# Layer C of a decoder step on one core: page numbers, the layout of turned pages, and when a cache is copied

## The chip, the core and the metric
The kernel runs on one core of one Trainium2 chip. The time is the device time of one execution in microseconds. It is given as the median of three runs before the change. Two levels of TensorE's clock appear in the profile, 1.2 and 2.4 GHz; the profile writes the granted clock as a share of the higher.

## The reference, cut to what matters
A two-layer decoder trunk is run for a prompt of 256 positions and for eight sample sequences of 8 new positions each with a past of 2048. The second layer (C) has three branches: compressed, selected and sliding. What the change touches is, for a sample sequence:

```python
cs_full = concat([cache_c_kv[page_table].reshape(8, 2048, 4, 2, 128), new rows])   # 16 pages of 128 rows a sequence
# compression of keys and of values: blocks of 32 rows that begin every 16 rows
ch = x[:, :n_ch * 16].reshape(b, n_ch, 16, 2, 128)
blocks = concat([ch[:, :-1], ch[:, 1:]], axis=2) + pos
h = silu(einsum('bnlgd,lde->bnge', blocks, w1) + b1)                   # 32 taps l, 127 blocks n, 2 heads g
k_cmp or v_cmp = einsum('bnge,ed->bngd', h, w2)
```

The new window caches of layer A are outputs too: for each group g with a window of 128, 512 or 2048 rows, `full[:, -window:]`, so all of the old cache but its first 8 rows is copied from input to output. It depends on no arithmetic.

## The kernel before, in words
The kernel is a row of seven blocks, each with its own program per engine and a barrier behind it. The fifth is `block_sample_c` (layer C for the eight sample sequences), the sixth `block_prompt_c` (layer C for the prompt), the seventh the output projection.

In `block_sample_c` every engine runs one body for sequence 0 and then a loop over sequences 1 to 7. In a sequence:

- SyncE (`load`) issues 16 page loads into `raw` (the rows that are compressed), the window `win`, 16 page loads into `sel` (the selected branch), and two loads of new values `vn` (`vnc` in the profile). A page is 128 rows of 512 floats, 256 KB. Its address comes from the page table: the table lies in SBUF as `pt`, and `values_load_multi_w_load_instructions` (L1581) reads the sequence's 16 numbers into SyncE's registers. Each quarter of `raw` and `sel` has one buffer, and SyncE waits until TensorE has used the last sequence's quarter (`turned` for `raw`, `pv_q` for `sel`).
- TensorE turns the 16 pages of `raw` (L1755, `turn`), ScalarE and VectorE evict them by turns into `xt` (L1669, `xtc` in the profile), TensorE runs 32 taps for keys and 32 for values over `xt` (L1803), and then turns and scores `win` and `sel`, softmaxes, turns the weights and multiplies by the values (L1788, L1790). `xt` is kept as [128, 4, 16, 128]: position n*16 + l stands at [l, n], so that each tap reads 127 neighbours.
- GpSimd fills `qc` with the sequence's queries and then issues one piece of the cache copy (`copy_kept`): the last quarter of group 2's window.

In `block_prompt_c` the sixteen heads are worked through one after another, with a bias table `tab` (`tpc`, 128 KB a head, two buffers) that SyncE loads for each. GpSimd issues the rest of the cache copies there, one pair each time a head's values are done (`pv_done`): one piece of group 2 and then group 0's eight (L2053), and beside them all eight of group 1 (L2057).

The order is written out by hand, engine by engine. DMAs of SyncE go in order of its program; what it waits for or computes in registers holds up all that follows.

Of the kernel before, what the change touches and what calls it, by code (L numbers as in the profile page):

```python
# [10 lines left out]
I32 = mybir.dt.int32  # L11
# [4 lines left out]
P = 128  # L16
D = 2048
NP = 256
NB, NQ = 8, 8
NS = NB * NQ  # L20
T = NP + NS
PAST = 2048
# [1481 lines left out]
def block_sample_c(nc, k):  # L1504
# [3 lines left out]

    with k.scope():
        k.compress = cmp = Compress(k)  # L1510
        pt = k.sb("pt", [1, NB * NPG], I32)
        raw = k.sb("raw", [P, NPG, 2 * CKV])
        sel = k.sb("sel", [P, NPG, 2 * CKV])
        win = k.sb("win", [P, WIN // P, 2 * CKV])
        xt = k.sb("xtc", [P, 4, CS, PAST // CS])
        qs = k.sb("qsc", [P, CH, NS])
        kn = k.sb("knc", [P, 2, CG, NS])
        vn = k.sb("vnc", [NQ, 2, CKV])
# [47 lines left out]
        with nc.Block() as block:  # L1566
            @block.sync
            def _(sp):
                sp.dma_start(pt[:, :], k.page_table.rearrange("b n -> (b n)").unsqueeze(0)).then_inc(pt_in, 16)
                cmp.sync(sp)  # L1570
                for i in range(4):
                    sp.dma_start(qs[:, 4 * i:4 * i + 4, :], k.z2[i * 512:(i + 1) * 512, NP:T].rearrange("(h d) t -> d h t", d=HD)).then_inc(small_in, 16)
                for i, c in enumerate((C_KS, C_KW)):
                    sp.dma_start(kn[:, i, :, :], k.z2[c:c + CKV, NP:T].rearrange("(g d) t -> d g t", d=HD)).then_inc(small_in, 16)
                sp.dma_start(ov[:, :], k.c_overlap).then_inc(small_in, 16)
                sp.dma_start(hs[:, :], k.c_hsum).then_inc(small_in, 16)

                sp.wait_ge(pt_in, 16)

                def load(b, first=False):  # L1580
                    _, numbers = nc.values_load_multi_w_load_instructions(  # L1581
                        pt[0:1, bass.ds(b * NPG, NPG)], engines=[mybir.EngineType.SP], min_val=0, max_val=k.cache_c_kv.shape[0] - 1)

                    def pages(dst, sems, lo, hi, frees, free_at):
                        for pg in range(NPG):
                            n = pg * NPIECE // NPG
                            if not first and pg % (NPG // NPIECE) == 0:
                                sp.wait_ge(frees, free_at(n))
                                settle(sp, k)
                            sp.dma_start(dst[:, pg, :], k.cache_c_kv[bass.ds(numbers[pg], 1)].rearrange("a t c g d -> (a t) (c g d)")[:, lo:hi]  # L1590
                                         ).then_inc(sems[n], 16)


                    pages(raw, raw_in, 0, 2 * CKV, turned, lambda n: b * NT - NT + NPG // NPIECE * (n + 1))
                    if not first:
                        sp.wait_ge(pv_q, b * 6 - 5)
                    sp.dma_start(win[:, :, :], k.cache_c_win[bass.ds(b, 1)].rearrange("a (r p) c g d -> p (a r) (c g d)", p=P)).then_inc(win_in, 16)
                    pages(sel, sel_in, 2 * CKV, 4 * CKV, pv_q, lambda n: b * 6 - 6 + (2 + n))
                    if not first:
                        sp.wait_ge(pv_q, b * 6)  # L1600
                    sp.dma_start(vn[:, 0, :], k.kv2[bass.ds(b * NQ + NP, NQ), 3 * CKV:4 * CKV]).then_inc(vn_in, 16)
                    sp.dma_start(vn[:, 1, :], k.kv2[bass.ds(b * NQ + NP, NQ), 5 * CKV:6 * CKV]).then_inc(vn_in, 16)

                load(0, True)
                with sp.Fori(1, NB) as b:
                    load(b)
                sp.wait_ge(o_ready, NB)
                sp.dma_start(k.mt[:, NP:T].rearrange("(h d) t -> d h t", d=HD), ot[:, :, :]).then_inc(o_stored, 16)
                sp.wait_ge(o_stored, 16)

            @block.gpsimd
            def _(pool):
# [32 lines left out]
                def copy_kept(b):  # L1645

                    row = 2 * NH * HD
                    keep = (GROUPS[2][0] - NQ) // 4
                    dst, src = (a.rearrange("b t a h d -> b (t a h d)")[bass.ds(b, 1), (lo + 3 * keep) * row:(lo + 4 * keep) * row]
                                .rearrange("b (m n) -> (b m) n", m=816) for a, lo in ((k.out_a_s[2], 0), (k.cache_a[2], NQ)))  # L1650
                    pool.dma_start(dst, src).then_inc(copied, 16)

                fill_q(0)
                copy_kept(0)
                with pool.Fori(1, NB) as b:
                    fill_q(b)
                    copy_kept(b)
                pool.wait_ge(copied, 16 * NB)
                pool.wait_ge(rows_out, 16 * n)

            def evac(eng, b, q, copy, sem):

                eng.wait_ge(turned, b * NT + (q + 1))
                bank = xb[q % 2]
                if q < TW:


                    nq = P // CS
                    copy(xt[:, :, :, q * nq:(q + 1) * nq], bank[:, :].rearrange("p (c n l) -> p c l n", c=4, l=CS)).then_inc(sem, 1)  # L1669
                elif q < TP:  # L1670
                    if q >= TW + 2:
                        eng.wait_ge(score_q, b * 10 + (q - TW - 1))
                    copy(ktt[:, q % 2, :, :], bank[:, :].rearrange("p (c n) -> p c n", c=4)).then_inc(sem, 1)
                else:
                    if q >= TP + 2:
                        eng.wait_ge(pv_q, b * 6 + (q - TP - 1))
                    if q < TP + 5:
                        copy(ptt[:, q % 2, :, :], bank[:, :].rearrange("p (c n) -> p c n", c=4)).then_inc(sem, 1)
                    else:
                        copy(ptt[0:NQ, q % 2, 0:2, :], bank[0:NQ, 0:2 * P].rearrange("p (c n) -> p c n", c=2)).then_inc(sem, 1)  # L1680
# [38 lines left out]
            def _(pe):  # L1719
# [73 lines left out]
                def one(b):  # L1793
                    for q in range(TW):
                        turn(b, q)
                    for i in range(2):
# [2 lines left out]
                            pe.wait_ge(evac_d, b * (NT // 2) + TW // 2)  # L1799
                            wait(pe, o_ready, b * 1)  # L1800
                        for l in range(CB):
                            n0 = l // CS
                            ins = pe.matmul((hb, m2)[i][:, 0:CG * NCS], cmp.w1[:, i, l, :],  # L1803
                                            xt[:, 2 * i:2 * i + 2, l % CS, n0:n0 + NCS], start=(l == 0), stop=(l == CB - 1))
                        ins.then_inc(h_done, 1)
                    turn(b, TW)
                    turn(b, TW + 1)
# [155 lines left out]
def block_prompt_c(nc, k):  # L1963
# [4 lines left out]
    with k.scope():  # L1968
# [50 lines left out]
        with nc.Block() as block:  # L2019
# [25 lines left out]
            def _(pool):  # L2045
                for g in range(CG):
                    pool.dma_start(q_all[:, g, :, :], k.z2[g * CHG * HD:(g + 1) * CHG * HD, 0:NP].rearrange("(j d) t -> d j t", d=HD)).then_inc(q_in, 16)

                row = 2 * NH * HD
                keep = GROUPS[1][0] - NQ  # L2050
                for n, p in enumerate(k.cache_pieces[23:]):
                    pool.wait_ge(pv_done, n + 3)
                    pool.dma_start(*p).then_inc(copied, 16)  # L2053
                    if n < NB:
                        dst, src = (a[n].rearrange("t a h d -> (t a h d)")[lo * row:(lo + keep) * row].rearrange("(m n) -> m n", m=2 * keep)
                                    for a, lo in ((k.out_a_s[1], 0), (k.cache_a[1], NQ)))
                        pool.dma_start(dst, src).then_inc(copied, 16)  # L2057
                pool.wait_ge(copied, 16 * (len(k.cache_pieces[23:]) + NB))

            @block.scalar  # L2060
            def _(act):
# [300 lines left out]
```

## Time and profile before

| | before |
|---|---|
| median of three runs | 3088.37 us (3084.26 to 3088.8) |
| profiled execution | 3088.37 us, span 3086.8 us |
| TensorE busy in matmuls | 2529.7 us, 82% |
| VectorE busy | 1302.1 us, 42% |
| ScalarE busy | 732.9 us, 24% |
| mean granted clock of TensorE | 0.881 |
| moved by DMA | 686.40 MB, mean 222 GB/s |

The span is the time between the first and the last event of the profile; the run has 1.6 us around it. Busy shares are means over stages that have different limits, so they say little about one of them. The sample part of layer C runs from about 2013 to 2670 us of the span and the prompt part from there to about 2920.

### The profile page before, as it was taken

The numbers are of one execution on the slowest core, as the hardware profiler recorded it, in microseconds if no ns is written. First come the engines' busy times: TensorE is split into PE (matmuls) and PEld (weight loads), VectorE is DVE, ScalarE is ACT, GpSimd is POOL, SyncE is SP. The second block draws the span as 40 slices with busy tenths as digits, with TensorE's granted clock in tenths as the row PEclk, the third lists the DMA queues.
The fourth block names the chain that finished last, engine by engine and source line by source line (L and its number), as shares of the span: only waits on it lengthen the run. The fifth ranks groups of instructions, "written<-read, shape, count | busy, mean of one in ns | idle before, by whom it ended". The sixth has DMA issues, their size and how long they took to land. (4 is left out here: it accounts for less than half of the span.)

```text
span 3086.8 us, 48648 instructions
## 1 busy us (share of the span) xinstructions
PE 2529.7 (82%) x18609; PEld 2313.8 (75%) x18609; DVE 1302.1 (42%) x2405; ACT 732.9 (24%) x1077; POOL 137.9 (4%) x308
## 2 busy tenths in 40 slices
PE   6899999899984779666969899198888888765497
PEld 3899999898983667556969899187777777754397
DVE  2436899352641233234332274013333333242455
ACT  1323333331331222112223333001111111121231
POOL 1000000000005000000000000300000000000000
PEclk8999999999996899757969999679999999765799
DMA  4566788553988999537617956765555553169362
GB/s 148 197 201 228 278 328 320 196 171 138 331 290 312 379 400 396 207 110 252 239 56 275 340 171 234 215 249 177 177 177 177 177 177 122 59 218 335 121 241 75
DMA packets 260268, 686.40 MB, mean 222 GB/s; under 512 B 31782, under 2 KB 83791, under 8 KB 256525
## 3 DMA queue, kind: packets, MB, share of 16 engines
q1 hardware_dynamic: 216430, 420.10, 39.3%
q0 software_dynamic: 17312, 229.03, 20.8%
q10 hardware_dynamic: 26400, 35.46, 3.1%
q8 instruction: 94, 1.54, 0.2%
q14 instruction: 32, 0.26, 0.0%
HBM read 631.32 MB, written 250.80 MB: 286 GB/s over the span
## 5 line engine op out<-in xcount | busy, mean ns | idle before, releaser
L392 DVE TENSOR_TENSOR w_lo<-w,w_hi 128x2048 fp32r<-128x2048 f32 x180 | 410.4, 2287 | 421.3 <-ACT w_hi L333 400.4
L304 PE MATMUL zb<-xh,w_hi 128*128 128x320 f32 x1664 | 494.4, 311 | 33.1 <-ACT w_hi L329 20.7
L333 ACT CAST w_hi<-w 128x2048 fp32r<-128x2048 f32 x176 | 335.6, 1909 | 727.5 <-PE zb L304 221.5
L304 PE MATMUL zb<-xT_lo,w_hi 128*128 128x320 f32 x1664 | 492.3, 310 | 0.0
L304 PEld LDWEIGHTS zb<-xh,w_hi 128*128 128x128 f32 x1664 | 315.8, 190 | 34.3 <-ACT w_hi L329 20.8
L304 PEld LDWEIGHTS zb<-xT_lo,w_hi 128*128 128x128 f32 x1664 | 314.0, 189 | 0.2
L310 PE MATMUL zb<-xh,w_lo 128*128 128x320 f32 x1664 | 266.1, 312 | 17.0 <-DVE w_lo L392 17.0
L310 PEld LDWEIGHTS zb<-xh,w_lo 128*128 128x128 f32 x1664 | 252.8, 191 | 18.0 <-DVE w_lo L392 18.0
L304 PE MATMUL zc<-xh,w_hi 128*128 128x320 f32 x704 | 210.6, 313 | 21.3 <-ACT w_hi L333 14.1
L304 PE MATMUL zc<-xn_lo,w_hi 128*128 128x320 f32 x704 | 210.0, 313 | 0.0
L972 PE MATMUL kps<-ident,ka 128*128 128x128 f32 x832 | 122.7, 294 | 59.0 <-DMA ka<-in_cache_a_kv 43.5
L972 PEld LDWEIGHTS kps<-ident,ka 128*128 128x128 f32 x832 | 97.2, 150 | 80.3 <-DMA ka<-in_cache_a_kv 41.6
L304 PEld LDWEIGHTS zc<-xh,w_hi 128*128 128x128 f32 x704 | 134.7, 191 | 21.7 <-ACT w_hi L333 14.3
L941 DVE COPY ktt<-kps 128x512 f32<-128x512 f32 x104 | 71.5, 691 | 168.0 <-PE kps L972 144.9
L304 PEld LDWEIGHTS zc<-xn_lo,w_hi 128*128 128x128 f32 x704 | 134.6, 191 | 0.0
L1803 PE MATMUL hb<-xtc,cmp_w 128*128 128x254 f32 x512 | 111.6, 379 | 6.7 <-issue 5.8
L941 ACT COPY ktt<-kps 128x512 f32<-128x512 f32 x104 | 60.8, 584 | 218.1 <-PE kps L972 218.1
L1803 PEld LDWEIGHTS hb<-xtc,cmp_w 128*128 128x128 f32 x512 | 96.6, 190 | 20.3 <-issue 8.4
L1803 PE MATMUL m<-xtc,cmp_w 128*128 128x254 f32 x512 | 111.0, 377 | 0.0
L310 PE MATMUL zc<-xh,w_lo 128*128 128x320 f32 x704 | 110.3, 308 | 0.0
L1803 PEld LDWEIGHTS m<-xtc,cmp_w 128*128 128x128 f32 x512 | 97.3, 190 | 12.3
L310 PEld LDWEIGHTS zc<-xh,w_lo 128*128 128x128 f32 x704 | 105.1, 188 | 0.0
(352 smaller groups left out, 3836.4 us busy)
## 6 DMA issues: line engine op xcount, KB each, us to landing
out<-in_cache_a_kv POOLq DMA_DIRECT2D x32, 4080.0 KB, 16.2
w<-in_w_in_even SPq DMA_DIRECT2D x104, 1024.0 KB, 6.0
ka<-in_cache_a_kv SPq DMA_DIRECT2D x24, 2048.0 KB, 17.0
va<-in_cache_a_kv SPq DMA_DIRECT2D x24, 2048.0 KB, 19.2
w<-in_w_in_odd SPq DMA_DIRECT2D x44, 1024.0 KB, 6.2
raw<-in_cache_c_kv SPq DMA_DIRECT2D x128, 256.0 KB, 5.5
sel<-in_cache_c_kv SPq DMA_DIRECT2D x128, 256.0 KB, 5.4
out<-in_cache_a_kv POOLq DMA_DIRECT2D x8, 4032.0 KB, 39.1
```

What stands on the lines that cost most here:

```text
L304: ins = pe.matmul(self.banks[c][:, 0:T], self.hi[:, q % 2, j, c * P:(c + 1) * P], x[:, q * self.kq + j, :], start=(q == 0 and j == 0 and m ...
L310: ins = pe.matmul(self.banks[c][:, 0:T], self.lo[:, q, j, c * P:(c + 1) * P], self.xh[:, q * self.kq + j, :], start=False, stop=(q == self ...
L333: act.copy(self.hi[:, q % 2, :, :], self.wt[:, q % 4, :, :]).then_inc(self.hi_ready, 1)
L392: dve.tensor_tensor(self.lo[:, q, :, :], self.wt[:, q, :, :], self.hi[:, q % 2, :, :], ALU.subtract).then_inc(self.lo_ready, 1)
L941: copy(ktt[:, buf, :], kps[buf][:, :]).then_inc(sem, 1)
L972: ins = pe.transpose(bank[:, j * P:(j + 1) * P], kt[g][:, r, h * HD:(h + 1) * HD], k.ident[:, :])
L1803: ins = pe.matmul((hb, m2)[i][:, 0:CG * NCS], cmp.w1[:, i, l, :], xt[:, 2 * i:2 * i + 2, l % CS, n0:n0 + NCS], start=(l == 0), stop=(l == ...
```

## The change
Three things are changed.

1. The page table no longer goes to SBUF. For each page, just ahead of its DMA, SyncE reads one number from the table in DRAM with `value_load`.
2. `xt` is [128, 4, 2048], in the order of positions. The eviction is a plain copy. A tap reads every sixteenth position.
3. Group 1's copy moves from the prompt block to the sample block: `copy_kept` issues two copies per sequence.

```diff
-        pt = k.sb("pt", [1, NB * NPG], I32)
-        xt = k.sb("xtc", [P, 4, CS, PAST // CS])
+        xt = k.sb("xtc", [P, 4, PAST])
...
-                sp.dma_start(pt[:, :], k.page_table.rearrange("b n -> (b n)").unsqueeze(0)).then_inc(pt_in, 16)
...
-                sp.wait_ge(pt_in, 16)
-
                 def load(b, first=False):
-                    _, numbers = nc.values_load_multi_w_load_instructions(
-                        pt[0:1, bass.ds(b * NPG, NPG)], engines=[mybir.EngineType.SP], min_val=0, max_val=k.cache_c_kv.shape[0] - 1)
-
                     def pages(dst, sems, lo, hi, frees, free_at):
                         for pg in range(NPG):
                             n = pg * NPIECE // NPG
                             if not first and pg % (NPG // NPIECE) == 0:
                                 sp.wait_ge(frees, free_at(n))
                                 settle(sp, k)
-                            sp.dma_start(dst[:, pg, :], k.cache_c_kv[bass.ds(numbers[pg], 1)].rearrange("a t c g d -> (a t) (c g d)")[:, lo:hi]
+                            page = sp.value_load(k.page_table[bass.ds(b, 1), pg:pg + 1], min_val=0, max_val=k.cache_c_kv.shape[0] - 1)
+                            sp.dma_start(dst[:, pg, :], k.cache_c_kv[bass.ds(page, 1)].rearrange("a t c g d -> (a t) (c g d)")[:, lo:hi]
                                          ).then_inc(sems[n], 16)
...
                 def copy_kept(b):
                     row = 2 * NH * HD
-                    keep = (GROUPS[2][0] - NQ) // 4
...
-                    pool.dma_start(dst, src).then_inc(copied, 16)
+                    for g, part, parts, m in ((1, 0, 1, 2 * (GROUPS[1][0] - NQ)), (2, 3, 4, 816)):
+                        keep = (GROUPS[g][0] - NQ) // parts
...
+                        pool.dma_start(dst, src).then_inc(copied, 16)
...
-                    nq = P // CS
-                    copy(xt[:, :, :, q * nq:(q + 1) * nq], bank[:, :].rearrange("p (c n l) -> p c l n", c=4, l=CS)).then_inc(sem, 1)
+                    copy(xt[:, :, q * P:(q + 1) * P], bank[:, :].rearrange("p (c n) -> p c n", c=4)).then_inc(sem, 1)
...
-                            n0 = l // CS
                             ins = pe.matmul((hb, m2)[i][:, 0:CG * NCS], cmp.w1[:, i, l, :],
-                                            xt[:, 2 * i:2 * i + 2, l % CS, n0:n0 + NCS], start=(l == 0), stop=(l == CB - 1))
+                                            xt[:, 2 * i:2 * i + 2, l:l + CS * (NCS - 1) + 1:CS], start=(l == 0), stop=(l == CB - 1))
...
                 for n, p in enumerate(k.cache_pieces[23:]):
                     pool.wait_ge(pv_done, n + 3)
                     pool.dma_start(*p).then_inc(copied, 16)
-                    if n < NB:
-                        dst, src = (a[n].rearrange("t a h d -> (t a h d)")[lo * row:(lo + keep) * row].rearrange("(m n) -> m n", m=2 * keep)
-                                    for a, lo in ((k.out_a_s[1], 0), (k.cache_a[1], NQ)))
-                        pool.dma_start(dst, src).then_inc(copied, 16)
```

SyncE at the head of the loop over sequences 1 to 7 of `block_sample_c`, before (`pt` is the page table in SBUF; ISA rows are operations on registers):

```order
L1581 TENSOR_LOAD pt
L1581 ISA x32
L1588 ISA
L1590 ISA
L1590 DMA raw<-in_cache_c_kv 128x512
L1590 ISA
L1590 DMA raw<-in_cache_c_kv 128x512
```

The same place after (`in_page_table_ptr` holds the table's address, `in_page_table` is the table in DRAM):

```order
L1583 TENSOR_LOAD in_page_table_ptr
L1583 ISA
L1583 REGISTER_ALU
L1583 TENSOR_LOAD in_page_table
L1583 ISA x2
L1584 ISA
L1584 DMA raw<-in_cache_c_kv 128x512
L1583 TENSOR_LOAD in_page_table_ptr
```

One load of 16 numbers ahead of the loop body has become two loads of two words and one word ahead of each of the 32 pages.

GpSimd in the same loop and in the prompt block, before (64x16320 is a piece of group 2, 64x16128 is group 1, 16x15360 is group 0):

```order
L1651 DMA out<-in_cache_a_kv 64x16320
L1655 REGISTER_ALU
L1655 COMPARE_AND_BRANCH
L1566 UNCONDITIONAL_BRANCH
L2259 ISA
L2044 UNCONDITIONAL_BRANCH
L2047 DMA qpa_c<-z 128x8x256 x2
L2053 DMA out<-in_cache_a_kv 64x16320
L2057 DMA out<-in_cache_a_kv 64x16128
L2053 DMA out<-in_cache_a_kv 16x15360
L2057 DMA out<-in_cache_a_kv 64x16128
```

And after:

```order
L1646 DMA out<-in_cache_a_kv 64x16128
L1646 ISA
L1646 DMA out<-in_cache_a_kv 64x16320
L1650 REGISTER_ALU
L1650 COMPARE_AND_BRANCH
L1565 UNCONDITIONAL_BRANCH
L2246 ISA
L2037 UNCONDITIONAL_BRANCH
L2040 DMA qpa_c<-z 128x8x256 x2
L2044 DMA out<-in_cache_a_kv 64x16320
L2044 DMA out<-in_cache_a_kv 16x15360 x8
```

Group 1's eight copies have left the prompt block; each stands ahead of group 2's piece in its sequence of the sample block.

## Rows read from the trace of the kernel before

**Rows 1.** The page, busy share of DMA in 40 slices of 77 us.

```profile
DMA  4566788553988999537617956765555553169362
```

**Rows 2.** Stretches: length, busy PE, PEld, DVE, ACT, POOL; clock, DMA share, GB/s.

```profile
2133.00:2214.00 81.00, 71.75 (x414) 61.66 (x413) 28.80 (x63) 14.18 (x30) 0.98 (x3) 0.96 0.50 173
2820.00:2840.00 20.00, 10.09 (x36) 8.04 (x36) 5.64 (x29) 3.07 (x14) 0.98 (x2) 0.56 1.00 333
2880.00:2900.00 20.00, 15.37 (x104) 12.50 (x104) 15.71 (x84) 9.20 (x42) 0.00 (x0) 1.00 0.04 13
```

**Rows 3.** TensorE in order of time, sequences 1 and 7: start, length, what.

```profile
2132.08 13.95 PE L1803 MATMUL hb<-xtc,cmp_w 128*128 128x254 f32 x64 [0.83 <-issue]
...
2159.56 1.04 PE L1755 MATMUL xb<-ident,win 128*128 128x128 f32 x8
...
2162.22 0.60 PE L1755 MATMUL xb<-ident,sel 128*128 128x128 f32 x4
...
2174.31 0.63 PE L1755 MATMUL xb<-ident,sel 128*128 128x128 f32 x4
...
2605.32 13.95 PE L1803 MATMUL hb<-xtc,cmp_w 128*128 128x254 f32 x64 [0.83 <-issue]
...
2646.08 0.60 PE L1755 MATMUL xb<-ident,sel 128*128 128x128 f32 x4
...
2669.50 0.45 PE L1850 MATMUL m<-ident,orowc 128*128 128x128 f32 x1 [2.43 <-DVE orowc L1952]
```

**Rows 4.** SyncE's queue in order of time: its first pages, and a sequence.

```profile
2020.14 9.88 SPq L1590 DMA_DIRECT2D raw<-in_cache_c_kv  x16
...
2121.33 0.34 SPq L1601 DMA_DIRECT2D vnc<-kv  x1
...
2128.33 9.44 SPq L1590 DMA_DIRECT2D raw<-in_cache_c_kv  x16
2180.25 0.38 SPq L1597 DMA_DIRECT2D win<-in_cache_c_win  x1
2188.33 12.14 SPq L1590 DMA_DIRECT2D sel<-in_cache_c_kv  x16
```

**Rows 5.** Waits of the prompt loop: total, times, longest.

```profile
DVE scp L2200 <- DMA tpc<-toe_c: 82.2, 6, 15.8
```

**Rows 6.** TensorE in order of time, first scores of four heads.

```profile
2744.17 0.39 PE L2111 MATMUL spc<-kcp,qpc 128*128 128x15 f32 x2 [2.11 <-DVE qpc L2165]
...
2869.39 0.60 PE L2111 MATMUL spc<-kcp,qpc 128*128 128x15 f32 x2 [13.08 <-DVE qpc L2165]
...
2883.77 0.39 PE L2111 MATMUL spc<-kcp,qpc 128*128 128x15 f32 x2 [1.79 <-DVE qpc L2165]
...
2890.63 0.39 PE L2111 MATMUL spc<-kcp,qpc 128*128 128x15 f32 x2 [1.41 <-DVE qpc L2165]
```

**Rows 7.** The page, DMA issues: count, KB each, us to landing.

```profile
out<-in_cache_a_kv POOLq DMA_DIRECT2D x8, 4032.0 KB, 39.1
```

**Rows 8.** Line 1590, page loads: ns least/median/most, and us to landing.

```profile
L1590 SPq FUSED_REGOPS  x256: 37/37/42, 2020.0 to 2594.5; - x128
...
DMA to landing us min/median/max: 2.6/5.5/14.4
```

**Rows 9.** Lines 1669, 1673 and 2092: ns least/median/most, first and last start.

```profile
L1669 DVE COPY xtc<-xb x64: 690/691/693, 2041.5 to 2604.5; 128x512 f32<-128x512 f32 x64
...
L1673 DVE COPY kttc<-xb x40: 677/681/693, 2081.4 to 2648.3; 128x512 f32<-128x512 f32 x40
...
L2092 PE MATMUL spc<-xkp,cmp_w x64: 398/399/400, 2693.5 to 2706.9; 128*128 128x30 f32 x64
```

**Rows 10.** Line 1581, page numbers: ns least/median/most, first and last start.

```profile
L1581 SPq FUSED_REGOPS  x128: 147/147/185, 2015.9 to 2523.7; - x128
...
L1581 SPq TENSOR_LOAD <-pt x8: 1140/1148/1190, 2014.6 to 2518.6; - x8
```

More of the change, by code:

```diff
@@ L1647, in copy_kept @@
                     row = 2 * NH * HD
-                    keep = (GROUPS[2][0] - NQ) // 4
-                    dst, src = (a.rearrange("b t a h d -> b (t a h d)")[bass.ds(b, 1), (lo + 3 * keep) * row:(lo + 4 * keep) * row]
-                                .rearrange("b (m n) -> (b m) n", m=816) for a, lo in ((k.out_a_s[2], 0), (k.cache_a[2], NQ)))
-                    pool.dma_start(dst, src).then_inc(copied, 16)
+                    for g, part, parts, m in ((1, 0, 1, 2 * (GROUPS[1][0] - NQ)), (2, 3, 4, 816)):
+                        keep = (GROUPS[g][0] - NQ) // parts
+                        dst, src = (a.rearrange("b t a h d -> b (t a h d)")[bass.ds(b, 1), (lo + part * keep) * row:(lo + (part + 1) * keep) * row]
+                                    .rearrange("b (m n) -> (b m) n", m=m) for a, lo in ((k.out_a_s[g], 0), (k.cache_a[g], NQ)))
+                        pool.dma_start(dst, src).then_inc(copied, 16)
                 fill_q(0)
@@ L1657, in _ @@
                     copy_kept(b)
-                pool.wait_ge(copied, 16 * NB)
+                pool.wait_ge(copied, 2 * 16 * NB)
                 pool.wait_ge(rows_out, 16 * n)
@@ L2047, in _ @@
                     pool.dma_start(q_all[:, g, :, :], k.z2[g * CHG * HD:(g + 1) * CHG * HD, 0:NP].rearrange("(j d) t -> d j t", d=HD)).then_inc(q_in, 16)
-                row = 2 * NH * HD
-                keep = GROUPS[1][0] - NQ
                 for n, p in enumerate(k.cache_pieces[23:]):
@@ L2053, in _ @@
                     pool.dma_start(*p).then_inc(copied, 16)
-                    if n < NB:
-                        dst, src = (a[n].rearrange("t a h d -> (t a h d)")[lo * row:(lo + keep) * row].rearrange("(m n) -> m n", m=2 * keep)
-                                    for a, lo in ((k.out_a_s[1], 0), (k.cache_a[1], NQ)))
-                        pool.dma_start(dst, src).then_inc(copied, 16)
-                pool.wait_ge(copied, 16 * (len(k.cache_pieces[23:]) + NB))
+                pool.wait_ge(copied, 16 * len(k.cache_pieces[23:]))
             @block.scalar
```

## The prediction

> **What bounds the kernel now.** I read in this order: the DMA row of the page, the granted clock and DMA share by stretch, the waits of the prompt part of layer C, then the order of time of TensorE and of SyncE's queue in one sequence of the sample part. The DMA row [rows 1] shows two nearly even plateaus: about half busy in slices 27 to 33 (the sample loop over eight sequences), and full at slices 35 to 37 (the prompt loop over sixteen heads). The stretches say it closer [rows 2]: a sample stretch has TensorE busy 71.75 of 81 us at clock 0.96 with DMA at 0.50; a prompt stretch has DMA at 1.00 with 333 GB/s and TensorE busy 10.09 of 20 us; the same prompt loop a little later, with DMA at 0.04, has TensorE busy 15.37 of 20.
>
> So the sample loop is bound by TensorE's own chain. The tap matmuls of the compression start at 2132.08 in sequence 1 and at 2605.32 in sequence 7 [rows 3]: 473.24 / 6 = 78.9 us a sequence, of which the taps take 27.5 (2132.08 to the turn of `win` at 2159.56). SyncE's queue is far from this: 16 pages in 9.44 us, and then it sits until a buffer comes free [rows 4]. The prompt loop is bound by DMA for six heads: VectorE waits 82.2 us in 6 times for the 128 KB bias table `tpc` [rows 5], which stands behind the copies that GpSimd issued. Head starts on TensorE run from 2744.17 to 2869.39 over these six, 20.9 us each, and 6.86 us from 2883.77 to 2890.63 without that traffic [rows 6].
>
> **Moved copies.** Eight copies of 4032 KB, 39.1 us to landing [rows 7], leave the prompt loop, 33.0 MB, which is 99 us of DMA at 333 GB/s [rows 2]. What is left there is one 4080 KB piece and eight of 960 KB, 3 us of DMA for each head of 6.86 us. The six slow heads then take 6 x 6.86 = 41.2 us in place of 125.2: a gain of 84.0; I keep 82 (the wait row), because the 4080 KB piece still stands ahead of one table load. Less than nothing is excluded, since the traffic only shrinks; more than 84 is too, since nothing else waits for DMA there. In the sample loop each sequence moves 4.13 MB more, 12.4 us at 333 GB/s in a loop whose DMA is half idle [rows 2]. They are issued just before the next `sel` pages, which go out from 2188.33 and are first wanted at 2162.22 + 78.9 = 2241.1 [rows 3, 4]: 53 us of room for pages that land in a median of 5.5 us [rows 8]. I take 0, and 99 us as the upper end.
>
> **Layout of the turned pages.** The eviction loses its reordering. With it, VectorE takes 691 ns; the plain one of `kttc`, of the same size, takes 681 [rows 9]: I take 0 (8 x 8 x 10 ns = 0.6 us, on an engine that is waited for only in part). The tap matmuls now read columns 64 bytes apart. The only row with such a read is the prompt's, 30 columns instead of 254, at clock half: 64 instructions between 2693.5 and 2706.9, 213 ns each [rows 9], the same pitch as the 254 columns have now (27.5 us / 128 = 215 ns). At 30 columns the weight load hides the read, so that row allows anything from the present 0.84 ns a column to 7.1 ns, that is 0 to +1,640 us over eight sequences (27.5 x 8 x 7.45). I take 0 for it alone, by the eviction, which today reads exactly this step out of PSUM and loses 1.5%; a doubling (+27.5 us a sequence) is a rival below, and in the forecast it would lie beside something longer.
> The Trainium skill, "SBUF — State Buffer", section "The DMA port swizzle", says that SBUF delivers full rate only if at least two accesses in a row fall in one 16-byte line, which these columns never do. No row here shows what TensorE pays for it; by that rule the taps would slow down, and the doubling below is what it would mean.
>
> **Page numbers.** This decides. Before, SyncE reads 16 numbers with one TENSOR_LOAD per sequence, 1,148 ns [rows 10], and checks them (first check 2015.9, first page 2020.14, so 0.26 us a number [rows 4, 10]). After, the order shows for every one of the 32 pages of a sequence two dependent TENSOR_LOADs (the table's address, two words, and then the number, one word, out of DRAM), two more register operations, the same checks, and then the DMA. The page needs the number and the number needs the address: nothing of it overlaps on SyncE. Per page:
> - the page's own issue today, 9.44 / 16 = 0.59 us [rows 4]
> - the check, 0.26
> - two register operations, 37 ns each [rows 8] and about as much between: 0.16 (estimate)
> - two loads. No row shows a load of one word from DRAM. Below, it could cost next to nothing (1,148 / 16 = 72 ns a word); above, DRAM under the load of sixteen busy DMA engines could take far longer than SBUF: an end of 2.3 us, twice the row. The nearest row is the whole load, 1.15 us; with fewer words I take 1.10, and 0.03 between.
>
> Sum: 0.59 + 0.26 + 0.16 + 2 x 1.13 = 3.27 us; 32 pages are 104.6, and with `win` (0.38) and `vnc` (0.34, twice) and gaps (0.3) a sequence costs SyncE 106.0 us, against TensorE's 78.9. SyncE then never waits for a buffer: the first `sel` pages are free some 72 us after their load began (52.3 for sixteen, 5.5 to land, 14.0 from the last turn, 2174.31, to the release, 2188.33 [rows 3, 4]), and SyncE comes back to them after 106. It issues from 2014.6 [rows 10] to 2014.6 + 8 x 106.0 = 2862.6, the last page some 1 us before that. It lands 5.5 us later [rows 8], and from the turn of the last piece, 2646.08, to the last turn, 2669.50 [rows 3], the tail is 23.4 us: 2890.5 instead of 2669.5, +221 us. Of the waits, what stands behind a slow page on SyncE is every later page, `win` and `vnc`; TensorE waits for all of them.
>
> Net: 221 - 82 = +139 us. The profiled execution took 3088.37 us (its span 3086.8 and 1.6 around it), which is also the median of the three runs, 3084.26 to 3088.8: 3088 + 139 = 3227 us.
>
> How steep this is: each 0.1 us on a load is 0.2 x 32 x 8 = 51 us. SyncE stops being the bound at 2.42 us a page (77.5 / 32), a load of 0.68 us; and the whole change is worth nothing where SyncE's last page lands so that the loop ends 82 us later, 8 x 88.6 us, 2.73 us a page, a load of 0.83 us.
> The Trainium skill, "DMA: Bandwidth & Descriptors", section "Latency and other measured facts", gives a register load a floor of about 600 ns, and HBM 0.2 us on average but 2 us at high load. By the floor a page would take 2.27 us and the queue would be hidden, which is the first rival; by its high load the forecast is too low. The row of 1,148 ns lies between and is for sixteen words of SBUF.
>
> **The rivals.**
> 1. Faster: single-word loads are short (0.68 us or less) and the strided read is free. SyncE stays hidden but for the start, where its first 16 pages take 16 x 2.27 = 36 us at a load of 0.6 instead of 9.9, and the first sequence starts its taps about 6 us late. 3088 - 82 + 6 = 3012 us. For it: one word is less than sixteen. Against it: two dependent round trips per page, and DMA at half load beside them. It decides below a load of 0.83 us.
> 2. Only the read is slow: loads short, taps at twice the time, TensorE's sequence 78.9 + 27.5 = 106.4 us. 3088 + 8 x 27.5 - 82 = 3226 us. For it: every column has a step of 64 bytes. Against it: the eviction's 691 to 681 ns, and the prompt's matmuls, which show no loss but could not.
> 3. The copies cost in the sample loop what they give in the prompt loop, with loads and read free: 3088 + 99 - 82 = 3105 us. Against it: half of the DMA time is idle there.
> 4. Both slow: the two bounds are 106.0 and 106.4 us and lie beside one another, so this is the forecast, a few us later.
>
> **How the numbers follow.** Forecast (SyncE bound, with or without a slower read) 0.50; rival 1, 0.21; rival 2, 0.24; rival 3, 0.05. The forecast's own range goes with the load: 0.83 us gives 3088, 1.3 us gives 3330; above that lie some 0.15 in all (a load over 1.3, or taps slower than twice), which I leave out. The range that takes in rival 1 is 3005 to 3345. A difference of under 0.2% (6 us) can't be told from none here. Faster: 0.21 of rival 1. Same: 0.02, a load close to 0.83. Slower: the rest, 0.77.
>
> **What would show it.** Right: TENSOR_LOAD rows 512 times (two for each of 256 pages) near 1.1 us; page issues 3.3 us apart without a pause in the sample loop; TensorE waiting for `raw` and `sel`; sequences 106 us apart; the prompt loop some 82 us shorter, with the wait for `tpc` gone. Wrong: pages 2.4 us apart or less (rival 1 or 2, told apart by the pitch of the tap matmuls, 215 or 430 ns), or waits for `tpc` that stay.

## The result, and the profile after

The changed kernel takes 3279.59 us (median of 4 runs, 3275.68 to 3285.91) against 3086.32 us for the kernel before (4 runs on the same chip, 3064.2 to 3088.8). The ratio is 1.0645, 95% interval 1.0592 to 1.0699: slower by 193 us. The profiled execution took 3270.58 us, its span is 3268.9, and TensorE's mean granted clock is 0.894 (before: 0.881), so a lower clock isn't the cause. 3227 us were forecast.

The page of the changed kernel: busy share of DMA in 40 slices, two groups of instructions, and two DMA issues (count, KB each, us to landing).

```profile
DMA  5566897537889996384387667355435544513272
...
L1796 PE MATMUL hb<-xtc,cmp_w 128*128 128x254 f32 x512 | 221.3, 606 | 6.7 <-issue 3.3
L1796 PE MATMUL m<-xtc,cmp_w 128*128 128x254 f32 x512 | 220.6, 605 | 0.0
...
raw<-in_cache_c_kv SPq DMA_DIRECT2D x128, 256.0 KB, 2.6
...
out<-in_cache_a_kv POOLq DMA_DIRECT2D x8, 4032.0 KB, 15.3
```

The full plateau of the prompt loop [rows 1] is gone. The copies of 4032 KB land in 15.3 us instead of 39.1 [rows 7]. But the sample block, still at about half load, is longer, and the 1024 tap matmuls are busy for 442 us where they had 223.

Cut into parts (us from the start of the span, of the two profiled executions):

| part | before | after | difference |
|---|---|---|---|
| up to the sample block's first matmul, not touched | 2011.5 | 1989.0 | -22.5 |
| sample block up to its last turn | 658.0 | 932.2 | +274.2 |
| first turn to last scores of the prompt block | 218.5 | 145.0 | -73.5 |
| the rest | | | +3.9 |
| sum | | | +182.1 |

The first row has the same instructions in both kernels, and runs of the kernel before lie up to 42 us apart (3062.1 to 3103.75 over all chips, 33 us on one of them), so nothing says that it is an effect of the change. About 15 of the 22 us arise between 1283 and 1423 us. The stretch 1300 to 1350, before and after (length, busy PE, PEld, DVE, ACT, POOL, clock, DMA share, GB/s):

```profile
1300.00:1350.00 50.00, 34.17 (x123) 27.38 (x121) 19.52 (x56) 6.26 (x15) 0.00 (x0) 0.56 0.44 130
...
1300.00:1350.00 50.00, 31.71 (x153) 26.09 (x154) 21.76 (x60) 6.22 (x15) 0.00 (x0) 0.78 0.44 130
```

TensorE's granted clock was 0.56 there before and 0.78 after; what made it differ isn't shown. What the change does is the two rows below the first: +274.2 and -73.5.

**The sample block.** TensorE in order of time in sequence 1, the start of sequence 2, and sequence 7: start, length, what, and in brackets the idle time before it.

```profile
2165.87 1.06 PE L1749 MATMUL xb<-ident,raw 128*128 128x128 f32 x8 [0.93 <-DMA raw<-in_cache_c_kv]
...
2169.20 27.62 PE L1796 MATMUL hb<-xtc,cmp_w 128*128 128x254 f32 x64 [0.83 <-ACT xtc L1663]
2196.65 27.58 PE L1796 MATMUL m<-xtc,cmp_w 128*128 128x254 f32 x64
2224.05 1.05 PE L1749 MATMUL xb<-ident,win 128*128 128x128 f32 x8
...
2276.32 27.62 PE L1796 MATMUL hb<-xtc,cmp_w 128*128 128x254 f32 x64 [0.83 <-ACT xtc L1663]
...
2827.25 27.62 PE L1796 MATMUL hb<-xtc,cmp_w 128*128 128x254 f32 x64 [0.83 <-issue]
```

64 taps take 27.62 us instead of 13.95 [rows 3]: 429 ns each instead of 215. The taps of sequences 1 and 7 are (2827.25 - 2169.20) / 6 = 109.7 us apart; over all eight sequences the mean is 109.3 (107.1 to 112.5), before 78.9. SyncE's queue in the same stretch:

```profile
2101.18 53.36 SPq L1584 DMA_DIRECT2D raw<-in_cache_c_kv  x16
2154.80 0.39 SPq L1591 DMA_DIRECT2D win<-in_cache_c_win  x1
2164.43 39.25 SPq L1584 DMA_DIRECT2D sel<-in_cache_c_kv  x16
...
2204.75 0.28 SPq L1596 DMA_DIRECT2D vnc<-kv  x1
2210.16 56.74 SPq L1584 DMA_DIRECT2D raw<-in_cache_c_kv  x16
```

Sixteen pages of `raw` take 53 to 57 us here and up to 60 in later sequences, where they took 9.44 [rows 4], and the queue starts again 109 us later. In steady state it waits for no buffer: even the 9.2 us between `win` and the first page of `sel` are reads, 6.87 us for the address and 1.22 for the number, and of the 5.1 us between `vnc` and the next `raw` page 2.6 pass between the loop's branch and the next instruction (0.2 in the kernel before) and 1.6 in two reads. TensorE waits for it: the turns of `raw` (L1749) lose 45.6 us in 12 waits for the DMA, 30.0 of it in the first sequence. Sample and prompt stretch (length, busy PE, PEld, DVE, ACT, POOL, clock, DMA share, GB/s):

```profile
2169.00:2276.00 107.00, 97.68 (x404) 62.14 (x404) 28.69 (x64) 14.17 (x30) 1.48 (x4) 0.97 0.49 165
...
2933.00:3078.00 145.00, 126.69 (x644) 107.86 (x644) 82.60 (x433) 46.59 (x210) 4.47 (x9) 0.72 0.34 113
```

Here the busy share misleads: TensorE is busy 97.68 of 107 us, and its clock is high. Yet both bounds stand at about that length. TensorE has some 106 us of work, 27.5 of them a loss inside its own matmuls, and SyncE hands out a sequence every 109.

**The number reads** (ns least/median/most, first and last start), of the whole execution, then of the stretch 2134 to 2165 that begins with the issue of the two cache copies, then of 2165 to 2205:

```profile
L1583 SPq TENSOR_LOAD <-in_page_table_ptr x256: 835/1218/7454, 1996.2 to 2863.0; - x128
L1583 SPq TENSOR_LOAD <-in_page_table x256: 447/459/4089, 1997.4 to 2864.5; - x128
...
L1583 SPq TENSOR_LOAD <-in_page_table_ptr x5: 1034/4242/7430, 2134.6 to 2164.8; - x5
L1583 SPq TENSOR_LOAD <-in_page_table x4: 447/1364/2266, 2135.9 to 2162.4; - x4
...
L1583 SPq TENSOR_LOAD <-in_page_table_ptr x15: 956/1102/1527, 2164.8 to 2201.3; - x15
L1583 SPq TENSOR_LOAD <-in_page_table x15: 447/450/502, 2166.5 to 2202.4; - x15
```

The medians look harmless, 1.22 + 0.46 us. The means are 1.56 and 0.67, because of the few reads that fall behind a cache copy: most address reads take 4 to 7.5 us there, number reads some 2. Over the whole block, within 26 us of a copy's issue the address read takes 4.77 us on average and otherwise 1.18; the number read 2.23 and otherwise 0.50.

**The prompt loop.** The one wait for the table that is left:

```profile
DVE scp L2187 <- DMA tpc<-toe_c: 3.2, 1, 3.2
```

It was 82.2 us in 6 times [rows 5]. Heads are 5.8 to 10.1 us long, where six of them had taken 20.9 on average [rows 6].

### The profile page after: what moved, and what is told of

It reads as the page before. It is cut to its first block and busy times, and to the rows that moved or that the text cites. A ratio compares the mean times of both kernels' runs of the same rounds, so it can differ in the third digit from the quotient of the medians.

```text
span 3268.9 us, 49787 instructions
## 1 busy us (share of the span) xinstructions
PE 2742.4 (84%) x18609; PEld 2328.9 (71%) x18609; DVE 1302.6 (40%) x2405; ACT 733.8 (22%) x1077; POOL 138.2 (4%) x308
## 5 line engine op out<-in xcount | busy, mean ns | idle before, releaser
L1796 PE MATMUL hb<-xtc,cmp_w 128*128 128x254 f32 x512 | 221.3, 606 | 6.7 <-issue 3.3
L1796 PE MATMUL m<-xtc,cmp_w 128*128 128x254 f32 x512 | 220.6, 605 | 0.0
L1796 PEld LDWEIGHTS hb<-xtc,cmp_w 128*128 128x128 f32 x512 | 108.5, 213 | 115.5 <-issue 107.3
L1796 PEld LDWEIGHTS m<-xtc,cmp_w 128*128 128x128 f32 x512 | 105.5, 206 | 113.7 <-issue 113.7
L1749 PE MATMUL xb<-ident,raw 128*128 128x128 f32 x512 | 95.6, 348 | 54.6 <-DMA raw<-in_cache_c_kv 45.6
L1749 PEld LDWEIGHTS xb<-ident,raw 128*128 128x128 f32 x512 | 73.6, 177 | 75.8 <-issue 51.2
## 6 DMA issues: line engine op xcount, KB each, us to landing
out<-in_cache_a_kv POOLq DMA_DIRECT2D x8, 4032.0 KB, 15.3
```

The costliest lines, as they stand in the source:

```text
L1749: ins = pe.transpose(xb[q % 2][:, j * P:(j + 1) * P], src[j], k.ident[:, :])
```

## The experiments

### Each part alone, and layout with copies

The parts alone are the hunks of the change's diff, put into the kernel before one by one; in short:

```diff
 # pages alone
+                            page = sp.value_load(k.page_table[bass.ds(b, 1), pg:pg + 1], ...)
 # layout alone
+        xt = k.sb("xtc", [P, 4, PAST])
+                    copy(xt[:, :, q * P:(q + 1) * P], bank[:, :].rearrange("p (c n) -> p c n", c=4))...
+                                            xt[:, 2 * i:2 * i + 2, l:l + CS * (NCS - 1) + 1:CS], ...)
 # copies alone
+                    for g, part, parts, m in ((1, 0, 1, 2 * (GROUPS[1][0] - NQ)), (2, 3, 4, 816)):
...
-                    if n < NB:
```

> The kernel before with the page numbers alone changed (one read from DRAM ahead of each page). Theory A, each part has its own price and the queue of SyncE was near the bound: the changed kernel's queue needs 53.4 us for 16 raw pages, 39.3 for 16 sel pages and some 3 for the rest, 96 us a sequence, against TensorE's 78.9, so this kernel becomes bound by SyncE: sequences 90 to 96 us apart, 3086 + 30 at the start + 7 x 11 to 17 = 3195 to 3235 us. Rival B, the read alone bounds and the number loads are dear only because they stand beside two copies a sequence: pages at 2.4 us or less, sequences 79 us apart, about 3110 us.

> The kernel before with the layout of the turned pages alone changed (plain eviction, taps read every sixteenth position). Both theories: the tap matmul has a pitch of 0.430 in place of 0.215 us, and nothing hides it: 3086 + 8 x 27.5 = 3306 us, sequences 106.4 us apart. If the eviction's simpler form gave something back, less than that; if the slow read needs the other traffic, the pitch falls.

> The kernel before with group 1's copies alone moved to the sample block. Theory A: the prompt loop loses the 74 us that it loses in the changed kernel, and the sample loop stays at 78.9 us a sequence: 3012 us. Rival C: the copies cost something in the sample loop (a part of the 54 us that the changed kernel's sample block has beyond eight doubled taps), sequences 80 to 82 us apart: 3025 to 3045 us.

> The changed kernel with the page numbers as before (from SBUF, sixteen at a time): layout and copies changed. Theory A: the 54 us of the sample block beyond the doubled taps are the page numbers' (31 of them before the first taps), so this kernel is at 3086 + 220 - 74 = 3232 us and sequences are 106.4 us apart. Rival C, they are the copies': it stays at 3260 to 3280 us.

Against 3095.95 us for the kernel before on the same chip:

| kernel | us | ratio | interval | us between sequences |
|---|---|---|---|---|
| pages alone | 3265.18 | 1.0554 | 1.0525 to 1.0583 | 101.5 |
| layout alone | 3301.55 | 1.0679 | 1.0632 to 1.0726 | 106.5 |
| copies alone | 3013.18 | 0.9734 | 0.9714 to 0.9754 | 79.4 |
| layout and copies | 3231.75 | 1.0454 | 1.0426 to 1.0481 | 106.3 |

Pages alone: SyncE's queue, the turns of the last `raw` pages of a sequence on TensorE, the taps behind them, and the stretch of the first half of these taps (clock, DMA share and GB/s at its end).

```profile
2108.04 50.32 SPq L1584 DMA_DIRECT2D raw<-in_cache_c_kv  x16
2163.58 39.12 SPq L1584 DMA_DIRECT2D sel<-in_cache_c_kv  x16
...
2252.06 3.45 PE L1749 MATMUL xb<-ident,raw 128*128 128x128 f32 x16 [7.03 <-DMA raw<-in_cache_c_kv]
2263.42 3.84 PE L1749 MATMUL xb<-ident,raw 128*128 128x128 f32 x16 [7.91 <-DMA raw<-in_cache_c_kv]
2268.09 15.89 PE L1797 MATMUL hb<-xtc,cmp_w 128*128 128x254 f32 x64 [0.83 <-issue]
...
2268.10:2284.00 15.90, 15.90 (x65) 13.79 (x66) 0.00 (x0) 0.00 (x0) 0.00 (x0) 0.88 0.31 99
```

TensorE runs dry before each piece of `raw`, 114.2 us in 19 waits from 2133 to 2700. The page reads alone make SyncE the bound. (The taps take 15.89 us in place of 13.95 because the granted clock was 0.88 behind these waits; with SyncE as the bound that should cost little.) The kernel is slower than either theory said, 101.5 us a sequence and 3265 us against 90 to 96 and 3195 to 3235: the sum of 96 us had left out what lies between the groups of pages. Here 50.3 + 39.1 us are groups and some 12 us lie between them, of which 2.5 to 2.8 at the loop's branch.

Layout alone: TensorE.

```profile
2150.79 27.62 PE L1801 MATMUL hb<-xtc,cmp_w 128*128 128x254 f32 x64 [0.83 <-issue]
2178.24 27.58 PE L1801 MATMUL m<-xtc,cmp_w 128*128 128x254 f32 x64
```

With the numbers read as before, the taps take twice their time and the whole chain moves by it: 106.5 - 78.9 = 27.6 us a sequence. 8 x 27.5 = 220 were expected. The medians differ by 206; in the profile the sample block is 879.4 us long instead of 658.0, so 221 in the block itself.

The copies alone gain 83 us, with sequences 79.4 us apart: in that kernel the sample loop does take them for almost nothing. They do slow the `sel` pages, whose sixteen issues were 12.14 us [rows 4]:

```profile
2187.98 23.22 SPq L1590 DMA_DIRECT2D sel<-in_cache_c_kv  x16
```

A page of `sel` lands after 9.9 us instead of 5.4 (medians). Both fit into the room that it has there. Layout and copies came out at the expected 3232 us, in part by luck: the separate effects as measured on this chip, 206 and -83, give 3219. The two blocks do add up, with 877.2 us of sample block (879.4 with layout alone) and the prompt block as short as with the copies alone (142.9 and 142.5 us); where the 13 us arise isn't shown. Rival C, the copies as the cause of the 54 us, is out.

### What a number read costs

```diff
 # one word for each page, from the table in SBUF
+                            page = sp.value_load(pt[0:1, bass.ds(b * NPG + pg, 1)], ...)
 # four reads from DRAM, then four pages
+                            if pg % 4 == 0:
+                                four = [sp.value_load(k.page_table[bass.ds(b, 1), pg + i:pg + i + 1], ...) for i in range(4)]
+                            page = four[pg % 4]
 # sixteen numbers at once, from DRAM
-                        pt[0:1, bass.ds(b * NPG, NPG)], ...)
+                        k.page_table[bass.ds(b, 1), 0:NPG], ...)
```

> The kernel before, with each page's number read singly ahead of its DMA, but out of the table in SBUF: one load of one word, no load of an address. In the kernel with the number reads from DRAM the address load has a median of 1.23 us and the number load 0.47. Theory D, a load is dear because it stands right behind a DMA issue on SyncE and cheap otherwise, wherever it reads: this single load takes about 1.1 us (as the sixteen words did, which also stood behind DMA issues), a page takes 0.6 + 0.26 + 0.1 + 1.15 = 2.1 us, 68 us a sequence, hidden: 3095 + 10 at the start = about 3105 us. Rival E, the address load is dear because of where it reads and a load out of SBUF costs by its words: 0.1 to 0.5 us, 1.1 to 1.4 us a page, and the same total within 0.2%.

> The page numbers from DRAM as in the changed kernel (all else as before), but the eight loads of four pages stand together ahead of the four DMAs. The number of loads is the same, 512. Theory D, an address load is dear only behind a DMA issue: three of four then fall to about 0.5 us, a page takes some 0.55 us less, 2.1 to 2.6 us, 75 to 83 us a sequence, and the kernel comes to 3110 to 3150 us. Rival E, it is dear by where it reads: the address loads keep their median of 1.2 us, sequences stay 101 us apart, 3265 us.

> The kernel before with the sixteen numbers of a sequence read at once as before, but out of DRAM: one address load and one load of sixteen words per sequence. One word out of DRAM takes 0.46 us, two take 0.85, one word out of SBUF 0.27 and sixteen 1.15. If a load costs by its words, 0.38 us each, sixteen take 0.46 + 15 x 0.38 = 6.2 us, and the kernel stays at its time (a sequence of SyncE's queue gets 6 us longer and has 30 free): within 0.3% of before. If the words go out together, the load takes 0.5 to 1.5 us and the time is the same. So the time does not tell, the row does; either way the price of the change's page numbers is the count of 512 loads, not DRAM as such.

One word for each page from SBUF, then four reads ahead of four pages, then sixteen numbers at once from DRAM:

```profile
L1587 SPq TENSOR_LOAD <-pt x256: 262/268/485, 2010.5 to 2598.3; - x128
```

```profile
L1584 SPq TENSOR_LOAD <-in_page_table_ptr x256: 833/846/5826, 2010.6 to 2781.5; - x128
L1584 SPq TENSOR_LOAD <-in_page_table x256: 450/463/3047, 2011.7 to 2782.4; - x128
```

```profile
L1577 SPq TENSOR_LOAD <-in_page_table_ptr x8: 1190/1354/1737, 2013.2 to 2517.5; - x8
L1577 SPq TENSOR_LOAD <-in_page_table x8: 1708/1729/1953, 2014.4 to 2519.3; - x8
```

- From SBUF the kernel is as fast as before: 3086.84 against 3082.07 us, 1.0008 (0.998 to 1.0036). Reading page by page alone isn't the fault; it has to be from DRAM. Rival E was right: a word of SBUF takes 0.27 us also right behind a DMA issue.
- Four reads ahead of four pages: 3234.25, 1.0496 (1.0461 to 1.0532), sequences 97.9 us apart. The address read takes 0.85 us behind another read and about 1.23 behind a DMA issue. Neither theory was right: D wanted 3110 to 3150 us, E 3265. The pages within a group look cheaper (31.47 us for sixteen `sel` pages instead of 39.1), but the first four numbers are now read ahead of the first page:

```profile
2152.79 0.39 SPq L1594 DMA_DIRECT2D win<-in_cache_c_win  x1
2163.78 31.47 SPq L1587 DMA_DIRECT2D sel<-in_cache_c_kv  x16
```

  10.6 us pass between the two rows, 4.6 with pages alone (2158.63 + 0.39 to 2163.58). Over a sequence grouping saves (101.5 - 97.9) / 32 = 0.11 us a page and leaves SyncE the bound.
- Sixteen numbers at once from DRAM: 3090.28 against 3092.32, 0.9989 (0.997 to 1.0008). One address and one read of sixteen words cost 3.1 us a sequence in place of 1.15, and that vanishes. A further word costs (1729 - 459) / 15 = 85 ns; a further read costs SyncE a round trip with an address in front. So DRAM alone isn't the fault either; a read from DRAM for every page is.

### Pages with copies

```diff
 # the changed kernel with the layout as before
-        xt = k.sb("xtc", [P, 4, PAST])
+        xt = k.sb("xtc", [P, 4, CS, PAST // CS])
 # pages alone, and no cache copy in the sample block
-                copy_kept(0)
-                    copy_kept(b)
```

> The changed kernel with the layout as before: page numbers and copies changed. Theory A (two bounds side by side, the later one counts): SyncE needs 16 raw pages at 3.9 us and 16 sel pages at 2.6 beside two copies a sequence, 104 us, plus 4 to 6 for the rest and the wait for the sel buffers, about 108 us a sequence; the sample block then is about as long as with the doubled taps (932 us), the prompt loop 74 us shorter: 3245 to 3275 us. Rival, the copies do not slow the number loads: sequences at 101.5 us as with one copy, 3086 + 170 - 83 = 3175 us.

> The page numbers from DRAM as in the changed kernel, all else as before, and no cache copy at all in the sample loop (the last quarter of group 2's window is left out of the outputs). With one copy a sequence a raw page took 3.3 us and a sel page 2.65, sequences 101.5 us apart; with two copies 3.95 and 2.65, and 110.2. Theory C2, an outstanding copy is what makes number loads slow (address loads of 4.2 us in the stretch after two copies were issued, 1.1 us after it): without a copy raw pages take about 2.65 us like sel pages, none of the loads passes 3 us by much, and sequences are 2 x 16 x 2.65 + 3 = 88 us apart: 3265 - 7 x 13 = 3165 to 3180 us. Rival, raw pages are slow by themselves (by the loads and evictions of TensorE's turn that run beside them): 3.3 us and about 3260 us.

Pages with copies: 3267.65 against 3092.32, 1.0570 (1.0538 to 1.0602). SyncE's queue, and TensorE before the taps:

```profile
2174.38 39.14 SPq L1584 DMA_DIRECT2D sel<-in_cache_c_kv  x16
2220.00 60.71 SPq L1584 DMA_DIRECT2D raw<-in_cache_c_kv  x16
...
2271.75 3.58 PE L1750 MATMUL xb<-ident,raw 128*128 128x128 f32 x16 [7.21 <-DMA raw<-in_cache_c_kv]
2283.08 3.84 PE L1750 MATMUL xb<-ident,raw 128*128 128x128 f32 x16 [7.75 <-DMA raw<-in_cache_c_kv]
```

Pages without any copy beside them (the last quarter of group 2's window isn't copied at all): 3195.37 against 3094.52, 1.0331 (1.0298 to 1.0364).

```profile
2196.34 42.03 SPq L1584 DMA_DIRECT2D raw<-in_cache_c_kv  x16
L1583 SPq TENSOR_LOAD <-in_page_table_ptr x256: 880/1142/2980, 2013.6 to 2744.5; - x128
```

With the number of copies a sequence as the only thing that changes, the three kernels (this one, pages alone, pages with copies) form a row:

| copies in a sequence | one `raw` page, us | one `sel` page, us | longest address read, us | us between sequences |
|---|---|---|---|---|
| none | 2.71 | 2.66 | 3.0 | 92.4 |
| one (4080 KB) | 3.32 | 2.66 | 6.8 | 101.5 |
| two (and 4032 KB) | 3.93 | 2.64 | 8.1 | 110.2 |

Only `raw` pages get slower, and they are the ones whose reads fall behind the copies' issue. `sel` pages come later and stay at 2.64 to 2.66. So it is the reads that the copies slow. The kernel without copies lay 15 us above the 3165 to 3180 that had been expected for it: its sequences are 92.4 us apart, not 88. 16 x (2.71 + 2.66) = 85.9 of them are pages; the rest lies between the groups of pages (4.2 us from the end of `win`'s issue to the first `sel` page, and 2.5 to 2.8 at the loop's branch), which I had put too low.

### How the loss of the taps goes with the step

Only the tap matmuls' reads are changed, on top of layout alone. They read other positions than the block they belong to, so the compressed keys and values are other ones; the work is the same.

```diff
-                                            xt[:, 2 * i:2 * i + 2, l:l + CS * (NCS - 1) + 1:CS], ...
+                                            xt[:, 2 * i:2 * i + 2, l:l + (2, 4)[i] * (NCS - 1) + 1:(2, 4)[i]], ...
```

The second kernel has (3, 8) in place of (2, 4).

> Changed layout, numbers and copies as before, but the taps for keys read with a step of 2 positions (8 bytes) and those for values with a step of 4 (16 bytes), so they read other positions than the reference wants. The pitch of a tap instruction is 215 ns with neighbours and 429 with a step of 16. Theory F, what counts is whether two reads in a row share 16 bytes: step 2 stays at 215 ns, step 4 takes 429. Rival G, any step other than one costs: both at 429. Rival H, the loss grows with the step: step 2 and 4 in between.

> As the kernel with steps 2 and 4, but keys' taps read with a step of 3 positions (12 bytes) and values' with 8 (32 bytes); other positions than the reference wants. Measured: step 1 215 ns an instruction, step 2 227, step 4 449, step 16 429. Theory F, the loss comes where two reads in a row no longer share 16 bytes: with step 3 a pair shares them in one case of four, so about 1.75 times, 380 ns, and step 8 the full double, 430 to 450. Rival, the loss comes only at a step of 16 bytes and more: step 3 at about 230.

The two groups of 64 taps, first with steps 2 and 4, then with steps 3 and 8:

```profile
2239.39 14.70 PE L1801 MATMUL hb<-xtc,cmp_w 128*128 128x254 f32 x64 [0.83 <-issue]
2253.92 28.93 PE L1801 MATMUL m<-xtc,cmp_w 128*128 128x254 f32 x64
```

```profile
2249.12 21.82 PE L1801 MATMUL hb<-xtc,cmp_w 128*128 128x254 f32 x64 [0.83 <-issue]
2270.77 29.48 PE L1801 MATMUL m<-xtc,cmp_w 128*128 128x254 f32 x64
```

| step in floats (bytes) | 1 (4) | 2 (8) | 3 (12) | 4 (16) | 8 (32) | 16 (64) |
|---|---|---|---|---|---|---|
| ns a matmul of 254 columns | 215 | 227 | 338 | 449 | 458 | 429 |

Step 2 is nearly free, step 4 costs all that there is to lose, and nothing grows beyond. All these groups ran at a granted clock of 1.00. Theory F holds in kind, but its 380 ns for step 3 were too many. What fits is the number of 16-byte lines that the 254 columns touch: about 254, 190 and 127 lines at steps 4, 3 and 2 take 449, 338 and 227 ns, that is 1.77 to 1.79 ns a line, and with neighbours the columns themselves are the limit (215 / 254 = 0.85 ns each). Why step 16 takes 429 ns and not 449 isn't shown. The runs as a whole took 3222.09 and 3267.0 us (one execution each).

### All the copies in the sample block

```diff
+                    for g, part, parts, m in ((0, 0, 1, 2 * (GROUPS[0][0] - NQ)), (1, 0, 1, 2 * (GROUPS[1][0] - NQ)), (2, 3, 4, 816)):
...
-                for n, p in enumerate(k.cache_pieces[23:]):
```

> The kernel before with every cache copy of the prompt block moved to the sample block: group 1 and group 0 of each sequence beside the piece of group 2, and the last piece of group 2 behind the loop. Moving group 1 alone gave 3013 against 3096 us, with heads of 10.7 and 9.6 us left where the others take 7. If those two heads are the rest of the DMA wait, this gives another 6 us: about 3007 us. If the sample loop begins to wait for its pages (its sequences were 79.5 us apart with two copies), it is 3013 or more.

The kernel before with all of the prompt block's copies moved, group 0's and the last 4080 KB piece too: 3002.38 against 3082.07, 0.9741 (0.9713 to 0.9769). Its prompt stretch:

```profile
2681.00:2817.00 136.00, 112.53 (x637) 96.08 (x638) 81.23 (x429) 45.15 (x207) 0.00 (x0) 0.81 0.11 39
```

DMA is at 0.11 there, the wait for the bias table is gone, and heads are 5.8 to 8.3 us long. The prompt block is 6.6 us shorter than with group 1's copies alone (135.9 against 142.5), but the ratio is the same as that kernel's 0.9734. The further gain isn't shown; either of the two kernels beats both the kernel before and the changed one by far.

## Why the prediction was right or wrong

**Right: the direction, and two bounds side by side.** SyncE became the bound by its reads, every page waited for two of them, and the queue waited for no buffer. The combination named under rival 4 is what happened: 109.3 us a sequence, with the taps at twice their time. The kernels with one part each show both bounds: 101.5 us by the reads and 106.5 by the taps. Added up, the ratios of the parts alone would give 1.0967; since they cover one another, it is 1.0645. Taking the layout back out of the changed kernel gains 19.2 us of sample block (932.2 to 913.0), and its ratio (1.0570) has an interval that just touches that of the full change.

**Failed: moved copies, "I take 0" in the sample loop.** I looked at the share of DMA and at page loads with 53 us of room. For the kernel before this holds, though the pages of `sel` do get slower: copies alone gained 83 us. But the step was priced against the old SyncE, which reads once a sequence. In the new one, 64 dependent reads a sequence stand in the queue, and the address reads behind a copy mostly take 4 to 7.5 us. From one copy to two, a sequence goes from 101.5 to 110.2 us: 7 x 8.7 = 61 us of loop, and the start of the block on top. Pages with copies (1.0570) isn't faster than pages alone (1.0554): beside page reads from DRAM the copies' gain of 83 us is lost whole. Two parts of a change were costed each against the kernel before, and the loss is in their product.

**Failed: the layout, "I take 0 for it alone".** The eviction is a bad neighbour: it reads a step of 64 bytes out of PSUM on VectorE, at one column in about 1.35 ns (691 ns for 512), where TensorE takes one in 0.84 ns out of SBUF. No run separates the pace from the memory. The run with layout alone shows 429 ns for 215. By the step from 2 to 4 it is a matter of how many columns share 16 bytes. The Trainium skill, "SBUF — State Buffer", section "The DMA port swizzle", states just this: at least two accesses in one 16-byte line, or a penalty. The trace agrees, with 227 ns at two columns a line, 338 at four columns for three lines, 449 at one. The prediction named that rule and gave it the place of a rival.

**Failed: "it would lie beside something longer".** For the steady loop it nearly does. But the last sequence's taps begin after the last `raw` page and SyncE has nothing left beside them that is longer: from the last sequence's first tap to the end of the block there are 94.0 us instead of 64.2, +29.8, where I had carried over the old tail. A doubled step in a pipeline is hidden only where the other bound is still running; the tail pays in full.

**Mis-sized: the loads, and what lies beside the pages.** I took 1.10 us for each load. Measured: address 1.56 on average (median 1.22), number 0.67 (0.46). Their sum, 2.23, is what I had by chance, 2.20, from a pair of equal loads that don't exist. The row of 1,148 ns that I leaned on is sixteen words; one word of SBUF takes 268. Without copies a page would have been 2.7 us, so two errors cancel: loads taken too dear, and copies taken at nothing. With both, a page came to 3.83 us for `raw` and 2.61 for `sel`, 3.22 on average, where I had 3.27. That this is so close is luck. The term that was too small is the rest of a sequence: 109.3 - 32 x 3.22 = 6.3 us instead of 1.4, of which 2.5 to 2.8 at the loop's branch, where the kernel before shows 0.2. Together a sequence came to 109.3 instead of 106.0: 7 x 3.3 = 23 us.

**Mis-sized: the prompt loop.** 73.5 us came instead of 82. The wait for the table is gone but for 3.2 us, yet four of the heads behind which pieces of the remaining copies go out stay at 8.4 to 10.1 us instead of 6.86. With those copies gone too, heads are 5.8 to 8.3 us long.

The account closes: forecast +139; steady loop +23 and tail +30 (together the 53 by which 274.2 exceeds 221); prompt loop +8.5; the untouched parts -22.5 + 3.9. That is 182, the difference of the two profiled executions. The medians differ by 193, since the profiled execution of the changed kernel is 9 us below its median and that of the kernel before 2 above.

What stays open: why a small read takes 4 to 7 us behind an 8 MB copy (the copy's share of the DMA engines, the memory itself, or the path of SyncE's reads to it). The runs show when it happens, not where the read waits. Nor is it shown what made the granted clock differ in the untouched start, where most of the 22 us arise.

## What to carry to other kernels

Count how often a queue that issues DMAs must wait for a value: one read of many words is cheap from SBUF or DRAM (1.15 or 3.1 us for sixteen page numbers with the address), one read for every page from DRAM costs two round trips each, and these get longer behind a copy of 4 MB or more (the only sizes tried). When a change has several parts, cost each also beside the others: here what the copies took from "idle" DMA was free only as long as the critical queue did not wait for memory. And before a matmul operand is stored in another order, look at how many of its columns share 16 bytes: for the four-byte columns here two suffice, and one costs twice the time.

## What the runs showed of the hardware that was not expected

- A read of one word into a register of SyncE takes 268 ns from SBUF and 459 ns from DRAM; the address of a kernel argument takes 0.85 us behind another read and about 1.23 us behind a DMA issue. Each further word costs 59 ns from SBUF ((1148 - 268) / 15) and 85 ns from DRAM. The Trainium skill, "DMA: Bandwidth & Descriptors", section "Latency and other measured facts", gives such a load a floor of about 600 ns; the 268 and 459 ns lie below it, the address reads above. Its 2 us for an access to HBM at high load is exceeded: single address reads behind copies took up to 7.5 us in the changed kernel and 8.1 with pages and copies.
- TensorE's loss by the step of its moving operand (254 columns of four bytes) is a factor of about two and no more: 215 ns for neighbours, 449 at 16 bytes, 458 at 32, 429 at 64.
- VectorE's and ScalarE's evictions out of PSUM with a step of 64 bytes cost nothing to speak of (VectorE 691 against 681 ns, [rows 9]; ScalarE 586 against 585): the same step is nearly free for them out of PSUM and doubles TensorE's time out of SBUF.
- The branch of SyncE's loop takes 2.5 to 2.8 us until the next instruction with a read for every page in the loop body, 2.9 to 4.3 with four reads ahead of four pages, and 0.2 to 0.3 in the kernel before and in the one with a word from SBUF for every page. The slow ones have some 295 rows of SyncE in a turn, that last one 241; why the branch gets slow isn't shown.
